# An encoder layer with sixteen experts: the experts' down products by Strassen's scheme on column tiles of TensorE

## The edit

For all experts but the last, the prompt's down product is cut into halves: the 128 slots into two halves of 64, the 1024 hidden channels into two halves of 512, the 1024 output columns into two halves of 512. In place of eight products of halves there are the seven of Strassen's scheme (Winograd's form). Each of them, on 64 slots and 256 output columns, is a job for two 32-column tiles. A unit (`unit`) runs two jobs side by side on the four tiles, with four steps along the contraction; fourteen jobs of the prompt and four of the sample make nine units. DVE forms the sums of weights (`wt_sum`, sixteen subtractions of 128x512) between the last hidden tiles, and the sums of hidden values (`ht_sum`) after them. ACT copies partial results out of PSUM, already scaled by the gates, to the other half of the partitions (`halves_kept`), and DVE adds them to what remains in PSUM (`results`). The scatter waits for both. The last expert's down products stay as they were.

```diff
+        DT1, DT2, DT4 = at(64, 4, 512), at(72, 4, 512), at(80, 4, 512)
+        HS1, HS2, HS4, HSS = at(88, 4, 64), at(89, 4, 64), at(90, 4, 64), at(91, 4, CS)
+        DKEPT = [at(92 + i, 256) for i in range(7)]
...
+        DN, DKEPTS, DYS, DYA, DWT, DHT = 9, 7, 7, 3, 16, 5
+        LAST_DN = DN * (NE - 1)
+        LAST_Y = DYS * (NE - 1)
...
-                        sp.wait_ge(sem["dn_mm"], e * 3)
+                        sp.wait_ge(sem["dn_mm"], e * DN)
...
-                pool.wait_ge(sem["y_out"], e * 3 + 3)
+                pool.wait_ge(sem["y_out"], e * DYS + DYS)
+                pool.wait_ge(sem["y_act"], e * DYA + DYA)
...
-            def down_prompt(e, first):
+            def down_half(e, first):
+                a11, a12, a22 = HE[:, 0:4, CP // 2:CP], HE[:, 4:8, CP // 2:CP], HE[:, 4:8, 0:CP // 2]
+                b11, b21, b22 = WD[0][:, 0:4, :], WD[0][:, 4:8, :], WD[1][:, 4:8, :]
+                s3, t3 = HE[:, 0:4, 0:CP // 2], WD[1][:, 0:4, :]
+                s, q = slice(0, 256), slice(256, 512)
+                def unit(left, right):
+                    for k in range(4):
+                        for (bank, start, l, r, cols), side in ((left, 0), (right, 1)):
+                            for c in range(2):
+                                o = 2 * side + c
+                                lhs = l if l.shape[2] == CS else l[:, :, CS * c:CS * (c + 1)]
+                                rhs = cols[c] if isinstance(cols, tuple) else cols
+                                last = pe.matmul(PS[CS * o:CS * (o + 1), bank, 0:256], lhs[:, k, :], r[:, k, rhs],
+                                                 start=(start and k == 0), stop=(k == 3), tile_position=(0, CS * o),
+                                                 skip_group_check=not start)
+                    last.then_inc(sem["dn_mm"], 1)
+                xs1, xs2 = HE[:, 0:4, CP:CE], HE[:, 4:8, CP:CE]
                 wait("he_ready", e * 8 + 8)
+                wait("ed0", e * 16 + 16)
+                wait("ed1", e * 16 + 16)
                 if not first:
-                    wait("y_out", e * 3)
+                    wait("y_out", e * DYS)
+                    wait("y_act", e * DYA)
+                unit((6, True, a11, b11, s), (6, True, a12, b21, s))
+                unit((7, True, a11, b11, q), (7, True, a12, b21, q))
+                wait("ht_sum", e * DHT + 2)
+                wait("wt_sum", e * DWT + DWT)
+                wait("xet_ready", e * 4 + 8)
+                wait("dn_kept", e * DKEPTS + 1)
+                unit((6, False, HS2, DT2, s), (3, True, HS1, DT1, s))
+                wait("dn_kept", e * DKEPTS + 2)
+                unit((7, False, HS2, DT2, q), (4, True, HS1, DT1, q))
+                wait("ht_sum", e * DHT + 4)
+                wait("dn_kept", e * DKEPTS + 3)
+                unit((6, False, s3, t3, s), (5, True, xs1, t3, (s, q)))
+                wait("dn_kept", e * DKEPTS + 4)
+                unit((7, False, s3, t3, q), (5, False, HSS, b22, (s, q)))
+                wait("ht_sum", e * DHT + 5)
+                wait("dn_kept", e * DKEPTS + 5)
+                wait("y_out", e * DYS + 3)
+                unit((6, False, a22, DT4, s), (3, False, HS4, b22, s))
+                wait("dn_kept", e * DKEPTS + 6)
+                wait("y_out", e * DYS + 4)
+                unit((7, False, a22, DT4, q), (4, False, HS4, b22, q))
+                unit((5, True, xs1, b11, (s, q)), (6, True, xs2, b21, (s, q)))
+            def down_prompt(e):
                 for n in range(2):
-                    wait(f"ed{n}", e * 16 + 16)
                     product(PS[:, 6 + n, :], [(HE[:, f, 0:CP], WD[n][:, f, :]) for f in range(FF // P)]).then_inc(sem["dn_mm"], 1)
 
             def down_sample():
@@ -1570,27 +1624,24 @@
                                          start=(f == 0), stop=(f == FF // P - 1), tile_position=(0, CS * j))
                 last.then_inc(sem["dn_mm"], 1)
 
-            def down(e, first):
-                down_prompt(e, first)
-                wait("xet_ready", e * 4 + 8)
-                down_sample()
-
             turn_slots(0, True)
             gate_up(0, True)
             turn_slots(1, False)
-            down(0, True)
+            down_half(0, True)
             with pe.Fori(1, NE - 1) as e:
                 gate_up(e, False)
-                wait("y_out", e * 3)
+                wait("y_out", e * DYS)
+                wait("y_act", e * DYA)
                 turn_slots(e + 1, False)
-                down(e, False)
+                down_half(e, False)
...
+            def halves_kept(e, first):
+                lower, upper = slice(0, CP // 2), slice(CP // 2, CP)
+                def kept(n, src, dst, gate):
+                    act.activation(DKEPT[n][dst, :], src, ACT.Copy, scale=gate).then_inc(sem["dn_kept"], 1)
+                def row_out(dst, src, gate):
+                    act.activation(dst, src, ACT.Copy, scale=gate).then_inc(sem["y_act"], 1)
+                if not first:
+                    act.wait_ge(sem["scatter_p"], e * 16)
+                    act.wait_ge(sem["scatter_s"], e * 16)
+                own, swapped = gnow[lower, 0:1], gnow[lower, 1:2]
+                act.wait_ge(sem["gates_now"], e * 3 + 3)
+                for n in range(6):
+                    act.wait_ge(sem["dn_mm"], e * DN + (n + 1))
+                    kept(n, PS[lower, 6 + n % 2, 0:256], upper, own if n >= 4 else swapped)
+                row_out(YS[upper, :], PS[upper, 5, 0:256], gnow[upper, 2:3])
+                for n in range(2):
+                    act.wait_ge(sem["dn_mm"], e * DN + (n + 7))
+                    row_out(YP[lower, 256 * n:256 * n + 256], PS[lower, 6 + n, 0:256], own)
+                act.wait_ge(sem["dn_mm"], e * DN + DN)
+                kept(6, PS[upper, 6, 0:256], lower, gnow[upper, 2:3])
             silus(0, True)
+            halves_kept(0, True)
             with act.Fori(1, NE - 1) as e:
                 silus(e, False)
+                halves_kept(e, False)
 
...
-            def hidden(e):
+            def hidden(e, sums):
+                b11, b12, b21, b22 = (WD[n][:, k:k + 4, :] for k in (0, 4) for n in range(2))
+                parts = ((DT1, b12, b11), (DT2, b22, DT1), (b12, b12, b22), (DT4, b21, DT2))
                 for f in range(FF // P):
                     dve.wait_ge(sem["silu_ready"], e * 8 + (f + 1))
                     dve.tensor_tensor(HE[:, f, :], SL[:, f % 2, :], PS[:, f % 3, CE:2 * CE], ALU.mult).then_inc(sem["he_ready"], 1)
+                    if sums and 3 <= f < 7:
+                        n = f - 3
+                        if n == 0:
+                            dve.wait_ge(sem["ed0"], e * 16 + 16)
+                            dve.wait_ge(sem["ed1"], e * 16 + 16)
+                        if n in (1, 3):
+                            dve.wait_ge(sem["wt_sum"], e * DWT + 4 * n)
+                        out, l, r = parts[n]
+                        for k in range(4):
+                            dve.tensor_tensor(out[:, k, :], l[:, k, :], r[:, k, :], ALU.subtract).then_inc(sem["wt_sum"], 1)
+            def gates_taken(e, first):
+                if first:
+                    dve.wait_ge(sem["idx_ready"], 7)
+                for n, src in enumerate((gates[:, 0, bass.ds(e, 1)], gswap[:, bass.ds(e, 1)], gates[:, 1, bass.ds(e, 1)])):
+                    dve.tensor_copy(gnow[:, n:n + 1], src).then_inc(sem["gates_now"], 1)
+            def tokens_first(e):
+                dve.wait_ge(sem["he_ready"], e * 8 + 8)
+                dve.tensor_tensor(HS1, HE[:, 0:4, 0:CP // 2], HE[:, 4:8, 0:CP // 2], ALU.add).then_inc(sem["ht_sum"], 1)
+                dve.wait_ge(sem["ht_sum"], e * DHT + 1)
+                dve.tensor_tensor(HS2, HS1, HE[:, 0:4, CP // 2:CP], ALU.subtract).then_inc(sem["ht_sum"], 1)
+            def tokens_rest(e):
+                dve.tensor_tensor(HE[:, 0:4, 0:CP // 2], HE[:, 0:4, 0:CP // 2], HE[:, 0:4, CP // 2:CP], ALU.subtract).then_inc(sem["ht_sum"], 1)
+                dve.tensor_tensor(HSS, HE[:, 0:4, CP:CE], HE[:, 4:8, CP:CE], ALU.add).then_inc(sem["ht_sum"], 1)
+                dve.wait_ge(sem["ht_sum"], e * DHT + 2)
+                dve.tensor_tensor(HS4, HE[:, 4:8, CP // 2:CP], HS2, ALU.subtract).then_inc(sem["ht_sum"], 1)
 
             def results(e, first):
+                lower, upper = slice(0, CP // 2), slice(CP // 2, CP)
+                def added(dst, bank, rows, gate, n):
+                    dve.wait_ge(sem["dn_kept"], e * DKEPTS + (n + 1))
+                    dve.scalar_tensor_tensor(dst, PS[rows, bank, 0:256], gate, DKEPT[n][rows, :], ALU.mult, ALU.add
+                                             ).then_inc(sem["y_out"], 1)
                 if not first:
                     dve.wait_ge(sem["scatter_p"], e * 16)
                     dve.wait_ge(sem["scatter_s"], e * 16)
+                own, swapped = gnow[upper, 0:1], gnow[upper, 1:2]
                 for n in range(2):
-                    dve.wait_ge(sem["dn_mm"], e * 3 + (n + 1))
```

(62 more changed lines are left out.)

## The computation

```python
def expert_choice_ffn(h, w_router, w_gate, w_up, w_down):
    ...
    cap = EC_CAPACITY_FACTOR * T // N_EXPERTS
    aff = jax.nn.softmax((xt @ w_router).astype(F32), axis=-1)
    g, idx = lax.top_k(aff.T, cap)
    xe = xt[idx]
    he = jax.nn.silu(jnp.einsum('ecd,edf->ecf', xe, w_gate)) * jnp.einsum('ecd,edf->ecf', xe, w_up)
    ye = jnp.einsum('ecf,efd->ecd', he, w_down) * g[..., None].astype(h.dtype)
    y = jnp.zeros((T, D), h.dtype).at[idx.reshape(-1)].add(ye.reshape(-1, D))
    return y.reshape(B, L, D)
```

## The kernel as it stood

| what | value |
|---|---|
| time, median of 3 runs | 2697.42 us |
| span of the profiled execution | 2697.9 us |
| PE busy | 2593.0 us (96%) |
| DVE busy | 926.7 us (34%) |
| ACT busy | 419.4 us (16%) |
| POOL busy | 312.7 us (12%) |
| chain that ended last, PE's share | 90% |
| the prompt's down products and the gate and up products (L818, with others of that helper) | 53% of that chain |
| the sample's down products (L1568) | 2% of that chain |
| DMA, mean over the span | 117 GB/s |
| DMA, last thirteen of 40 slices | 238 to 287 GB/s |

### One profiled run, no edit

The page is one execution under the profiler, slowest core; times in us unless marked ns, Lnnn a source line. Parts: engine busy times, 40 slices in busy tenths (PEclk is TensorE's granted clock), DMA queues, the critical chain, the costliest instruction groups (busy, mean ns, idle before and its releaser), DMA issues.

```text
span 2697.9 us, 30070 instructions
## 1 busy us (share of the span) xinstructions
PE 2593.0 (96%) x12407; PEld 1790.7 (66%) x12407; DVE 926.7 (34%) x1591; ACT 419.4 (16%) x964; POOL 312.7 (12%) x310
## 2 busy tenths in 40 slices
PE   7999899999989999999999999959999999999997
PEld 4554455766567777764476486427887888788876
DVE  5566825266774121134510154381111111111113
ACT  3120000144451101102111032110000000000002
POOL 0120103200001001042210002001100100010001
PEclk9999999999999999999999999979999999999999
DMA  4110211000001010041012200137877787778776
GB/s 158 32 51 0 92 45 41 1 8 9 1 24 47 24 47 24 24 153 41 25 32 63 78 32 32 70 125 287 271 268 265 238 272 255 268 245 279 248 258 249
DMA packets 189944, 315.85 MB, mean 117 GB/s; under 512 B 6123, under 2 KB 69952, under 8 KB 189217
## 3 DMA queue, kind: packets, MB, share of 16 engines
q1 hardware_dynamic: 181952, 292.87, 31.3%
q0 software_dynamic: 7904, 21.76, 3.2%
HBM read 288.40 MB, written 26.21 MB: 117 GB/s over the span
## 4 chain that ended last, share of the span: by engine, by line
PE 90%; DVE 7%; ACT 1%; issue 1%; DMA 0%; SPq 0%; POOL 0%; POOLq 0%; DVEq 0%; ACTq 0%
PE banks L818 53%; PE banks L1149 9%; PE banks L1009 5%; PE banks L1322 4%; PE banks L1238 4%; PE banks L1416 3%; PE banks L1029 2%; PE banks L1085 2%; PE banks L1568 2%; DVE arena L2126 2%; PE banks L834 1%; PE banks L1044 1%; PE banks L1538 1%; DVE arena L2572 0%; DVE arena L2575 0%
## 5 line engine op out<-in xcount | busy, mean ns | idle before, releaser
L818 PE MATMUL banks<-arena 128*128 128x160 f32 (+3 forms) x7510 | 1541.3, 366 | 22.4 <-ACT arena L1640 8.1
L818 PEld LDWEIGHTS banks<-arena 128*128 128x128 f32 x7510 | 1140.9, 191 | 430.0 <-issue 376.5
L674 POOL TENSOR_TENSOR arena<-arena 128x512 f32<-128x512 f32 (+2 forms) x112 | 169.7, 1528 | 1209.1 <-DMA arena<-in_w_br_hyena 567.9
L1149 PE MATMUL banks<-arena 128*128 128x320 f32 x896 | 243.2, 432 | 0.5 <-ACT arena L1752 0.5
L2653 DVE TENSOR_TENSOR arena<-arena,banks 128x160 f32<-128x160 f32 x128 | 41.1, 321 | 521.8 <-ACT arena L1905 489.4
L1149 PEld LDWEIGHTS banks<-arena 128*128 128x128 f32 x896 | 169.8, 190 | 70.4 <-ACT arena L1752 1.0
L1905 ACT ACTIVATE arena<-banks 128x160 f32<-128x160 f32 x120 | 36.5, 304 | 764.5 <-PE banks L818 764.5
L1009 PE MATMUL banks<-arena 128*128 128x512 f32 (+1 forms) x384 | 142.9, 522 | 2.5 <-DVE arena L2166 2.5
L1238 PE MATMUL banks<-arena 128*128 128x512 f32 x280 | 122.6, 593 | 0.7 <-ACT arena L1796 0.7
L1322 PE MATMUL banks<-arena 128*128 128x320 f32 x448 | 121.0, 433 | 0.5 <-ACT arena L1829 0.5
L1322 PEld LDWEIGHTS banks<-arena 128*128 128x128 f32 x448 | 85.0, 190 | 36.7 <-ACT arena L1829 1.0
(11 more groups left out here) (257 smaller groups left out, 1755.5 us busy)
## 6 DMA issues: line engine op xcount, KB each, us to landing
arena<-in_w_exp_gate SPq DMA_DIRECT2D x32, 2048.0 KB, 8.1
arena<-in_w_exp_up SPq DMA_DIRECT2D x32, 2048.0 KB, 12.9
arena<-in_w_exp_down SPq DMA_DIRECT2D x32, 2048.0 KB, 18.0
arena<-in_w_in SPq DMA_DIRECT2D x36, 512.0 KB, 4.5
arena<-in_x_prompt SPq DMA_DIRECT2D x8, 1024.0 KB, 8.5
residual_rows<-arena SPq DMA_DIRECT2D x10, 512.0 KB, 2.6
normed_rows<-arena SPq DMA_DIRECT2D x10, 512.0 KB, 2.6
arena<-residual_rows SPq DMA_DIRECT2D x5, 1024.0 KB, 14.7
```

The costliest lines, as they stand in the source:

```text
L674: done.inc(pool.tensor_tensor(out, l, r, op))
L818: last = pe.matmul(out, l, r, start=(n == 0), stop=(n == len(pairs) - 1))
L1149: last = pe.matmul(PS[:, 3 * (g % 2) + bank, 0:GN], l[:, k, :], r[:, k, :], start=(k == 0 and which in (G1, G2, G5)), stop=(k == 3), skip_ ...
```

## On the chip

Faster: a run takes 0.9% less time than it did.

The kernel after takes 2676.7 us (median of 5 runs, 2674.68 to 2679.74) against 2700.41 us for the kernel before in the same session. The ratio is 0.991, with a 95% interval of 0.9899 to 0.9921: 23.7 us less. The spans of the profiled executions differ by about as much, 2672.6 us against 2697.9 us. Nearly all of it lies in the experts: from the first gate product to the end the kernel after takes 845.1 us (from 1827.51 us on) and the kernel before 869.8 us (from 1828.13 us on), 24.7 us less.

What follows compares the result with a forecast made beforehand. TensorE, 90% of the chain, was taken to bound the experts: a saving of 1.2 to 1.7 us an expert, times 15, 18 to 26 us, with 3 us allowed for waits, gave 2676 us, range 2664 to 2690.

Steps and rivals of the forecast that it cites:

- TensorE bounds the experts, so a shorter down stage shortens the whole: Through the experts: TensorE never rests and is 90% of the chain of waits, so shortening the down stage shortens everything.
- 36 steps at 0.43 to 0.449 us, 15.7 to 16.2 us: Down products of an expert: nine units of four steps replace 17.42 us, saving 1.2 to 1.7 us an expert.
- The saving comes from fewer products, not from the tiles: Down products: taken for granted in pricing nine units, 36 steps, against 17.42 us before; no separate size given.
- The vector work lies beside it: VectorE during hidden tiles: four subtractions, about 0.65 us each, 2.6 us, fit between tiles 4.35 us apart.
- the down weights landing just in time: Weight transfers: land 18 us after issue, about when the fourth hidden tile is done; some microseconds more would be absorbed.
- 0.2 us an expert for waits at the third unit and the handovers: Third unit and later handovers: tight places, allowed 0.2 us of waits an expert, 3 us in all.
- 3.3 us had been added up: VectorE before the third unit: gate copies, two sums and four transposed tiles take some 3.3 us, against two units' 3.5 us.
- The way to a slower kernel: handovers that outlast their unit: Handovers: six units wait 0.5 us each, 3 us an expert more, giving about 2720 us; slower given 0.04.
- the allowance of 3 us for waits: All experts together: waits allowed at 0.2 us an expert, 3 us in all.

## Review

### Why the prediction was right

The kernel went from 2700.41 to 2676.7 us, ratio 0.991 (0.9899 to 0.9921). The main cause is that TensorE makes 36 steps an expert for the down products where the work before was worth 40, in a stretch where nothing but TensorE sets the pace: the down products took 15.68 us in place of 17.42 us. (A step is four matmuls side by side on 32-column tiles; a unit is four steps.) The forecast was 2676 us with a range from 2664 to 2690. Its points:

- **TensorE bounds the experts, so a shorter down stage shortens the whole.** Shown. The units had 0.0 us of idle time before them in 15 experts. With one more unit of four steps an expert, and all of the new scheme still in place, the kernel took 2702.56 us: 15 units of 1.72 us were paid in full, and the gain was gone.
- **36 steps at 0.43 to 0.449 us, 15.7 to 16.2 us.** The low end was right. Nine units took 15.68 us: a step is 0.4315 us, and a start of some 0.15 us is paid once. The step of 0.449 us, read from the sample's short product before, held such a start in every eight steps. So 1.74 us came off the down products; 0.09 us of it went to the change from the transposes to the tiles (0.31 us from the last transposes to the first product, against 0.22 us; the plain product on the same tiles showed the same 0.31 us), and the period of an expert fell by 1.65 us.
- **The saving comes from fewer products, not from the tiles.** The prediction took this for granted; a run shows it. With the plain prompt product on the same 32-column tiles, 40 steps in all, the kernel took 2704.72 us, no faster than before (ratio 1.0009, 1.0 to 1.0019), and the prompt's part of an expert 13.84 us against 13.83 us.
- **The vector work lies beside it.** Shown. Without the sixteen subtractions of weights and the five sums of hidden values the kernel took 2676.34 us, the same, although VectorE had 151.8 us less to do from 1860 to 2575 us. The subtractions took 0.684 us each (the estimate was 0.65 us), four of them 2.49 us, and 1.62 us of idle time was left before the next hidden tile. The forecast had the down weights landing just in time, with some microseconds to spare; VectorE waited for them once in each of the fifteen experts, 14.3 us in all. The longest wait was 2.56 us, in the first expert, and the next hidden tile came about 0.95 us later than ScalarE's silu would have let it (1852.89 us, the silu done at 1851.90 us); TensorE did not wait for it.
- **0.2 us an expert for waits at the third unit and the handovers.** This was the term that was off: the waits were 0, the 0.0 us of idle time above. VectorE was done with the last hidden tile at 2227.48 and with the transposed tiles at 2230.05, 2.57 us where 3.3 us had been added up. The recorded lengths add up to 3.01 us, and the small operations start closer together than that (the gate copies are 0.14 us long and start 0.06 us apart). The third unit was due at 2227.80 + 2 x 1.726 = 2231.25, 1.2 us later, and 0.97 us after ScalarE's copy of the first unit's result (2229.81 + 0.47 = 2230.28).
- **The way to a slower kernel: handovers that outlast their unit.** The mechanism is real, and only the order of the units keeps it away. With two handovers an expert put directly between two units on the same bank, and no work added, the kernel took 2699.9 us: each cost TensorE 0.79 us (0.27 us from the unit's end to the copy, 0.47 us of copy, 0.05 us back), and the whole gain was lost. In the order of the change a unit of 1.73 us on the other bank lies over each.

The range was some 26 us wide for a sum whose terms were all in the trace; the allowance of 3 us for waits and the 0.019 us by which the price of a step was left open (36 x 15 x 0.019 = 10 us) were what was uncertain in it. That the forecast came within 1 us of the time is partly luck. It took 21.4 us off the 2697.42 us of the first three runs; the kernel before took 2700.41 us in five, and 23.7 us came off that. The base was 3 us too low and the saving 2.3 us too small, and the two nearly cancel.

The Trainium skill bears on two of these points. Its page "TensorE: Matmul & The Clock Gate", section "Measured speedup vs the span model", gives measured speedups for packs of small matmuls, 2.38 for three column tiles and 3.07 for four row tiles, short of 3 and 4. No run here times such a pack by itself; in the long runs of four column tiles here nothing was lost, as the same product took 13.84 us in place of 13.83 us. Its page "Perfetto Trace Analysis", section "Matmuls", advises that independent groups of matmuls rotate through different PSUM banks, so that ScalarE or VectorE can move the result of one group out of PSUM while the next runs; the trace agrees, with no wait in the change's order and 0.79 us for each handover where two groups on one bank follow each other.

### What to carry to other kernels

Where TensorE runs without a break, a scheme that saves products is worth its steps times the price of a step in a long stream, and vector work of many times the saving is free as long as it lies in idle time: here 10.0 us of VectorE's time an expert for the subtractions (149.4 us in fifteen) bought 1.65 us. The gain stands or falls with the order: between the end of a unit and the next use of its bank there must be other products to cover the handover. Here a unit of 1.73 us covered one that cost 0.79 us bare, and two bare handovers an expert ate all of the gain. To read the price of a step, take it from a long stream of the same form, since a short group carries its start with it.

### What the runs showed that had not been expected

Four 32-column tiles, each with its own weights, stream as fast as the whole array although they need eight times the records: 256 records of 128x256 took 13.84 us, 32 records of 128x512 took 13.83 us. Where a unit had to wait for ScalarE's copy of the unit just before it, TensorE took up work about 0.05 us after the copy ended, so most of the handover's 0.79 us is the 0.27 us before the copy and the 0.47 us of the copy itself. VectorE's records overlap: copies of 0.14 us started 0.06 us apart, and the operations whose lengths add up to 3.01 us were through in 2.57 us, so a sum of recorded lengths overstates a chain of small operations.
